# An announced back-edge: a branch hint for TensorE's loop over the experts of a streaming-encoder trunk

## The chip, the cores and the metric

The kernel runs on 1 core of one Trainium2 chip. The metric is the device time of one execution in microseconds. Before the change it was 1464.45 us, the median of 3 runs (1463.34 to 1464.57).

## The reference

Two layers work on 272 rows (16 meta tokens and 256 frames) of width 1024. Each layer has a mixer (four retention heads, and four latent-attention heads) and a feed-forward part, both behind an RMS norm. The feed-forward part of layer 0 is a dense SwiGLU. That of layer 1 sends each row to 2 of 8 experts, and its loop is what the change touches:

```
def swiglu(h, w_gate, w_up, w_down):
    return (jax.nn.silu(h @ w_gate) * (h @ w_up)) @ w_down

def moe_swiglu(h, router_w, w_gate, w_up, w_down):
    logits = (h @ router_w).astype(jnp.float32)
    top_val, top_idx = lax.top_k(logits, TOP_K)
    gates = jax.nn.softmax(top_val, axis=-1)
    ...
    out = jnp.zeros_like(h)
    for e in range(N_EXPERTS):
        out = out + gate_dense[..., e:e + 1] * swiglu(h, w_gate[e], w_up[e], w_down[e])
    return out
```

Here the width is 1024, the hidden width D_FF is 3584, N_EXPERTS is 8 and TOP_K is 2. All is float32. A last RMS norm gives the output, without the meta tokens.

## The kernel before

The first part, straight-line code on every engine, is layer 0 and the attention of layer 1; it ends with the routing at about 526 us. The second part, to 1441 us, is the experts, one pass for each. A pass gathers up to 96 rows of its expert, in three tiles of 32. TensorE (PE) first forms gate and up for four groups of 224 hidden columns per quarter (`up`, 32 units of weights of 896 KB), and then the product with the down weights (`down`, 16 units of 1024 or 512 KB). A unit is one DMA of weights into `moe_ring`, a ring of 12 places in SBUF.

- SyncE (SP) runs a loop of its own over the experts (`load_round`, line 419). For each unit it waits until TensorE has counted the unit that lay in the same place as used (`w_used`), which is the one 12 units earlier, and starts the DMA (line 431).
- TensorE waits in `arrival` (line 964) for a unit's DMA (`slot_in`), then multiplies. Every float32 product of the source is recorded as two matmuls and two weight loads, all at line 597, in the helper `mm`. The weight loads have a queue of their own, PEld, whose sequencer is called PEldq; the branch of the loop is recorded there.
- ScalarE and VectorE (line 1341, line 1747) have loops of their own for the activation, the product and the transposes. GpSimd, unrolled, gathers the rows of the pass after (line 547), and adds the results of a finished pass to rows in HBM (line 556).

The number of passes is read from a register at run time. With these inputs it is 8: the loop runs 7 times, and the last pass is a second copy of the code behind it (`expert(last, last=True)`), since it ends differently. Nothing but semaphores ties the engines' loops together. The loop of TensorE is closed by a compare-and-branch that goes back to the top 6 times and falls through once.

The order of the work is the order in which the code is written; there is no scheduler.

Of the kernel before, what the change touches and what calls it, by code (L numbers as in the profile page):

```python
# [165 lines left out]
def build(nc, stream, h0, gains, router_w, fnorm, consts, out):  # L166
    with ExitStack() as ctx:
# [417 lines left out]
        def _(pe):  # L585
# [463 lines left out]
            gather_first()  # L1049
            pe.wait_ge(rounds_ready, 1)  # L1050
            last = pe.value_load(rounds_sb[0:1, 1:2], min_val=EXPERTS - 1, max_val=PASSES - 1)
            with pe.Fori(0, last) as it:
                expert(it)
            expert(last, last=True)

# [829 lines left out]
```

## Time and profile before

| | |
|---|---|
| median of 3 runs | 1464.45 us |
| the profiled execution's own time | 1454.37 us |
| its span, first to last instruction | 1452.6 us |
| TensorE busy | 1397.5 us, 96% of the span |
| VectorE, ScalarE, GpSimd busy | 32%, 24%, 6% |
| mean granted TensorE clock | 0.985 of full speed |
| DMA | 445.62 MB, 307 GB/s over the span; some 390 GB/s among the experts |

The profile divides the span into 40 slices of 36.3 us; a digit is the busy share in tenths. The experts are the slices from the fifteenth on. The chain of waits follows the work that ended last back from the end. "Issue" in it is time in which the engine waited for nothing that the profile shows: no semaphore and no transfer. Registers, branches and semaphore instructions are not counted as busy, but the records of one source line do list them.

### The profile page before, as it was taken

The numbers are of one execution on the slowest core, as the hardware profiler recorded it, in microseconds if no ns is written. First come the engines' busy times: TensorE is split into PE (matmuls) and PEld (weight loads), VectorE is DVE, ScalarE is ACT, GpSimd is POOL, SyncE is SP. The second block draws the span as 40 slices with busy tenths as digits, with TensorE's granted clock in tenths as the row PEclk, the third lists the DMA queues.
The fourth block names the chain that finished last, engine by engine and source line by source line (L and its number), as shares of the span: only waits on it lengthen the run. The fifth ranks groups of instructions, "written<-read, shape, count | busy, mean of one in ns | idle before, by whom it ended". The sixth has DMA issues, their size and how long they took to land.

```text
span 1452.6 us, 34987 instructions
## 1 busy us (share of the span) xinstructions
PE 1397.5 (96%) x15514; PEld 877.0 (60%) x15514; DVE 460.6 (32%) x799; ACT 346.4 (24%) x601; POOL 84.1 (6%) x113
## 2 busy tenths in 40 slices
PE   9999999999999999989989989998998998999997
PEld 8889999999998963444573343352353343344344
DVE  7757777777785721101101100100100100110111
ACT  7666433333577430000000000000000000000001
POOL 1000000000000032010010010001001001001000
PEclk9999999999999999999999999999999999999999
DMA  9306544444333489999999999999999999999992
GB/s 367 122 35 257 190 176 176 175 175 176 123 124 135 169 327 418 417 389 404 411 359 392 413 399 344 414 407 342 411 407 343 405 413 346 395 407 392 418 419 83
DMA packets 74379, 445.62 MB, mean 307 GB/s; under 512 B 9212, under 2 KB 12240, under 8 KB 53104
## 3 DMA queue, kind: packets, MB, share of 16 engines
q1 hardware_dynamic: 67824, 433.04, 75.4%
q0 software_dynamic: 5536, 8.77, 2.3%
q8 instruction: 138, 2.26, 0.6%
q10 hardware_dynamic: 864, 1.40, 0.3%
q14 instruction: 17, 0.14, 0.0%
HBM read 438.20 MB, written 6.33 MB: 306 GB/s over the span
## 4 chain that ended last, share of the span: by engine, by line
PE 92%; issue 3%; DVE 2%; ACT 2%; DMA 1%; ACTq 0%; DVEq 0%
PE bank L597 90%; DMA hT<-h 1%; DVE w_lo L1388 1%; PE bank L601 0%; PE bank L695 0%; ACT w_hi L1066 0%; ACT scratch L1121 0%; DVE nmx L1473 0%; PE bank L701 0%; ACT scratch L1143 0%; PE bank L1035 0%; ACT scratch L1144 0%; ACT L1203 0%; DVE parts L1402 0%; DVE sq L1466 0%
## 5 line engine op out<-in xcount | busy, mean ns | idle before, releaser
L597 PE MATMUL bank<-moe_ring,hT 128*32 128x448 f32 x6144 | 589.9, 547 | 34.3 <-issue 33.5
L597 PEld LDWEIGHTS bank<-moe_ring,hT 128*32 128x32 f32 x6144 | 198.1, 111 | 423.0 <-issue 422.6
L597 PE MATMUL bank<-parts,w_hi 128*128 128x272 f32 (+1 forms) x2240 | 427.5, 289 | 2.2 <-DVE parts L1402 1.8
L597 PEld LDWEIGHTS bank<-parts,w_hi 128*128 128x128 f32 x2240 | 352.0, 188 | 5.7 <-issue 4.3
L597 PE MATMUL bank<-parts,w_lo 128*128 128x272 f32 (+1 forms) x1120 | 321.4, 287 | 0.0
L597 PE MATMUL bank<-moe_ring,scratch 128*32 128x256 f32 x5376 | 292.0, 379 | 0.0
L1711 DVE SCALAR_TENSOR_TENSOR hT<-bank,slot_norm,scratch 128x224 f32<-128x224 f32 x96 | 40.6, 423 | 791.6 <-ACT scratch L1294 791.6
L597 PEld LDWEIGHTS bank<-moe_ring,scratch 128*32 128x32 f32 x5376 | 181.6, 110 | 111.2 <-issue 4.1
L597 PEld LDWEIGHTS bank<-parts,w_lo 128*128 128x128 f32 x1120 | 210.9, 188 | 0.2
L1294 ACT ACTIVATE scratch<-bank,norm_now 128x224 f32<-128x224 f32 x96 | 43.0, 448 | 577.7 <-PE bank L597 577.7
L1388 DVE TENSOR_TENSOR w_lo<-ring,w_hi 128x2048 fp32r<-128x2048 f32 x68 | 154.6, 2287 | 41.0 <-ACT w_hi L1066 40.9
L1066 ACT ACTIVATE w_hi<-ring 128x2048 fp32r<-128x2048 f32 x68 | 129.6, 1912 | 90.1 <-PE bank L597 90.0
L1304 ACT ACTIVATE scratch<-bank,slot_gate 128x256 f32<-128x256 f32 x21 | 9.5, 474 | 244.7 <-PE bank L597 244.7
L1616 DVE TENSOR_TENSOR hT<-hT,bank 128x272 f32<-128x272 f32 x112 | 48.6, 435 | 20.9 <-PE bank L597 19.8
L547 POOL DMA_INDIRECT scratch<-hn_rows,row_of x24 | 24.9, 1038 | 517.0 <-DVE hT L1721 496.4
L556 POOL DMA_INDIRECT acc_rows<-scratch,row_of x21 | 33.5, 1593 | 208.9 <-ACT scratch L1304 204.6
L1714 DVE STREAM_TRANSPOSE scratch<-hT 128x224 f32<-128x224 f32 x96 | 39.5, 411 | 3.3
L597 PE MATMUL bank<-scratch 128*128 128x256 f32 (+5 forms) x176 | 30.4, 339 | 3.4 <-ACT scratch L1121 3.2
L597 PEld LDWEIGHTS bank<-scratch 128*128 128x128 f32 (+1 forms) x176 | 25.4, 183 | 8.9 <-ACT scratch L1121 3.6
L473 POOL MEMSET scratch<- 128x768 f32 x1 | 0.7, 740 | 486.2 <-ACT scratch L1256 486.2
L1121 ACT ACTIVATE scratch<-bank 128x272 f32<-128x272 f32 (+2 forms) x60 | 23.3, 433 | 9.1 <-PE bank L597 6.9
L1244 ACT ACTIVATE parts<-scratch 128x544 fp32r<-128x544 f32 x14 | 9.2, 659 | 58.8 <-DVE scratch L1631 58.8
(200 smaller groups left out, 501.6 us busy)
## 6 DMA issues: line engine op xcount, KB each, us to landing
moe_ring<-stream SPq DMA_DIRECT2D x256, 896.0 KB, 7.0
moe_ring<-stream SPq DMA_DIRECT2D x96, 1024.0 KB, 7.7
ring<-stream SPq DMA_DIRECT2D x68, 1024.0 KB, 4.9
moe_ring<-stream SPq DMA_DIRECT2D x32, 512.0 KB, 7.1
ring<-stream SPq DMA_DIRECT2D x4, 512.0 KB, 9.5
ring<-stream SPq DMA_DIRECT2D x2, 976.0 KB, 4.8
ring<-stream SPq DMA_DIRECT2D x2, 768.0 KB, 10.2
hT<-h ACTq DMA_DIRECT2D x4, 272.0 KB, 7.8
```

The lines of the kernel that those rows point to most:

```text
L547: pool.indirect_dma_start(out=x_rows[:, s, :], out_offset=None, in_=hn_quarters, in_offset=bass.IndirectOffsetOnAxis(ap=row_of[:, s, n:n + ...
L556: pool.indirect_dma_start(out=acc_quarters, out_offset=bass.IndirectOffsetOnAxis(ap=row_of[:, s, n:n + 1], axis=0), in_=ye[:, s, :], in_of ...
L597: return release(nc.tensor.matmul(dst, lhsT, rhs, start=start, stop=stop), inc)
L1066: A(w_hi[:, n % HSLOTS, :], slot(UNIT_OF[n]), ACT.Copy).then_inc(split_hi, 1)
L1121: A(dst[:, first_of(name, layer):], src(name, rows, cols), ACT.Copy).then_inc(out_free, 1)
L1244: A(ad_hi[c % 2], a_dense, ACT.Copy).then_inc(a_hi_ready, 1)
L1294: A(sil_moe[:, s, :], bank[UP_BANKS[g][s]][:, 0:FQ], ACT.Silu, scale=norm_now[:, s:s + 1]).then_inc(e_silu, 1)
L1304: A(ye[:, s, :], bank[DOWN_BANKS[s]][:, 0:256], ACT.Copy, scale=slot_gate[:, it, s:s + 1]).then_inc(ye_ready, 1)
L1388: V.tensor_tensor(w_lo[:, n % HSLOTS, :], slot(UNIT_OF[n]), w_hi[:, n % HSLOTS, :].bitcast(F32), ALU.subtract).then_inc(split_lo, 1)
L1616: V.tensor_tensor(hT[:, d, :], hT[:, d, :], bank[4 + d % 4][:, 0:L], ALU.add).then_inc(h_added, 1)
L1711: V.scalar_tensor_tensor(out=a_moe[:, s, :], in0=bank[UP_BANKS[g][s]][:, FQ:2 * FQ], scalar=slot_norm[:, it, s:s + 1], in1=sil_moe[:, s, : ...
L1714: V.transpose(ht[:, g, s, :], a_moe[:, s, :]).then_inc(ht_ready, 1)
```

## The change

TensorE's loop is opened by the general form of the loop for one engine, with the option that marks the top of the body as the place of a hint for the closing branch. The registers, bounds and body are the same.

```
-            with pe.Fori(0, last) as it:
+            with nc.Fori(0, last, engines=[pe.engine], hint_back_edge=True) as it:
                 expert(it)
             expert(last, last=True)
```

On TensorE, where the loop begins (ahead of the first matmuls of the first pass), the program before and after differ in this place alone. L1052 is the loop, L1051 the reading of the number of passes, L964 the first wait for a unit of weights:

```order
@@ -2377,4 +2377,5 @@
 L1051 ISA x2
 L1052 UNCONDITIONAL_BRANCH
+L1052 BRANCH_PREFETCH_HINT
 L1052 ISA
 L964 ISA
```

One instruction is new. It stands behind the branch that enters the loop, so inside the body, and is executed at the top of each of the 7 passes of the loop. Nothing else moves, and the other four engines' programs are the same.

## Rows read from the trace of the kernel before

**Rows 1.** The page: busy time by engine, and slices.

```profile
PE 1397.5 (96%) x15514; PEld 877.0 (60%) x15514; DVE 460.6 (32%) x799; ACT 346.4 (24%) x601; POOL 84.1 (6%) x113
...
DMA  9306544444333489999999999999999999999992
```

**Rows 2.** Chain of waits, 550 to 1453 us: start us, us, what (all issue pieces over 1 us).

```profile
634.80 6.07 issue
640.86 110.44 PE bank L597 x1439
751.31 5.23 issue
...
866.83 5.63 issue
...
982.82 5.14 issue
...
1098.59 5.18 issue
...
1214.52 6.26 issue
1220.78 215.67 PE bank L597 x2824
```

**Rows 3.** Records of line 1052 (the loop), all: ns min/median/max; then around three pass ends.

```profile
L1052 PEldq COMPARE_BRANCH  x7: 76/6653/7352, 633.4 to 1329.7; - x7
...
L1052 PEldq COMPARE_BRANCH  x1: 7167/7167/7167, 633.4 to 633.4; - x1
L1052 PEldq FUSED_REGOPS  x1: 53/53/53, 640.7 to 640.7; - x1
...
L1052 PEldq COMPARE_BRANCH  x1: 76/76/76, 1329.7 to 1329.7; - x1
```

**Rows 4.** Records of the lines of ScalarE's and VectorE's loops.

```profile
L1341 ACTq COMPARE_BRANCH  x7: 40/45/54, 635.1 to 1331.3; - x7
...
L1747 DVEq COMPARE_BRANCH  x7: 50/56/73, 600.1 to 1296.4; - x7
```

**Rows 5.** DMA queues between 751.3 and 756.5 us, and between 1330.9 and 1336 us.

```profile
q8 instruction: 2, 0.03, 4.3%
...
q8 instruction: 1, 0.02, 1.2%
```

**Rows 6.** Busy time in stretches: passes 1, 2 and 7.

```profile
core 0: us, PE busy (x) PEld busy (x) DVE busy (x) ACT busy (x) POOL busy (x), PEclk, DMA share, GB/s
526.20:634.80 108.60, 108.60 (x1440) 48.45 (x1440) 10.44 (x28) 7.52 (x17) 19.96 (x35) 1.00 0.98 396
640.86:751.31 110.45, 110.44 (x1440) 64.67 (x1440) 10.39 (x27) 6.11 (x14) 3.12 (x3) 0.99 1.01 399
...
1220.78:1330.88 110.10, 110.10 (x1440) 44.51 (x1444) 11.89 (x33) 5.89 (x14) 3.18 (x3) 0.98 0.98 386
```

**Rows 7.** The same view: 3 us behind a gap, behind the last boundary.

```profile
1220.80:1223.80 3.00, 3.00 (x20) 0.83 (x24) 0.00 (x0) 0.00 (x0) 0.00 (x0) 0.50 0.87 189
1331.00:1334.00 3.00, 3.00 (x40) 0.97 (x34) 0.00 (x0) 0.89 (x4) 2.58 (x2) 1.00 1.01 412
```

**Rows 8.** DMA from 640.86 to 1220.78 us (five whole periods).

```profile
DMA packets 37737, 226.05 MB, mean 390 GB/s; under 512 B 4497, under 2 KB 6424, under 8 KB 29987
...
q8 instruction: 70, 1.15, 0.8%
```

**Rows 9.** DMA from 561 to 631 us, and from 1330.9 to 1346 us.

```profile
DMA packets 4857, 29.28 MB, mean 418 GB/s; under 512 B 666, under 2 KB 670, under 8 KB 3311
...
DMA packets 1253, 5.65 MB, mean 374 GB/s; under 512 B 139, under 2 KB 523, under 8 KB 1250
```

**Rows 10.** Weight loads' time to landing, line 431: 561 to 631; 1103.8 to 1214; 1340 to 1343 us.

```profile
DMA to landing us min/median/max: 11.2/12.3/13.3
...
DMA to landing us min/median/max: 5.0/7.1/9.7
...
moe_ring<-stream SPq DMA_DIRECT2D x2, 896.0 KB, 9.7
```

**Rows 11.** Records of line 597: first and last start of the up and down matmuls.

```profile
L597 PE MATMUL bank<-moe_ring,hT x6144: 537/539/956, 526.2 to 1402.7; 128*32 128x448 f32 x199
L597 PE MATMUL bank<-moe_ring,scratch x5376: 379/379/404, 598.3 to 1440.3; 128*32 128x256 f32 x200
```

**Rows 12.** Who waited for whom, SP's queue, whole span.

```profile
SPq L431 <- PE bank L597: 693.7, 372, 10.1
```

## The prediction, made before the changed kernel had run

> **What bounds the kernel now.** Read the busy time first. TensorE is busy for 96% of the span, the others for at most 32% [rows 1], so only TensorE's time and its gaps can matter much. DMA has the digit 9 in nearly every slice among the experts, so it is the second suspect. Next, the chain of waits from 550 us on. It is TensorE's line 597 but for six pieces called "issue": 6.07, 5.23, 5.63, 5.14, 5.18 and 6.26 us, together 33.51 us [rows 2]. They lie 116 to 117 us apart, one at the end of each of the first six passes. The seventh pass ends at 1330.88 us inside a piece that runs from 1220.78 us for 215.67 us without a gap [rows 2].
>
> The records of the loop's line tell what the gaps are. The closing branch of TensorE runs 7 times with a median of 6653 ns and a maximum of 7352 ns, but the last, which falls through, takes 76 ns [rows 3]. The first is issued at 633.4 us, some 1.4 us before the matmuls already queued run out at 634.80 us, and 1.4 + 6.07 is about its 7.17 us plus the few instructions behind it. So the whole gap is the taken branch, less 1.4 us that queued matmuls cover. The taken branches of ScalarE and VectorE, whose loops go round as often, have medians of 45 and 56 ns [rows 4]; being taken is thus not what costs. What differs is the length of the body: a pass of TensorE has 1440 matmuls and 1440 weight loads [rows 6]. And two instruction fetches fall into the gap from 751.3 to 756.5 us, where the last boundary has one in as long a stretch [rows 5]. The branch waits for the code at the top of the body to be fetched anew.
>
> **What the change removes.** If the hint has the code there by the time of the branch, the branch falls to the order of 76 ns, which the 1.4 us of queued matmuls hide. The last boundary shows just that for a branch that goes on to code already there. That removes 33.51 us.
>
> Behind each gap there is a second cost. [...] Pass 1, which began at full clock, takes 108.60 us, passes 2 and 7 take 110.45 and 110.10 [rows 6]. Passes 2 to 7, each the time between its gaps in the chain, sum to 1330.88 - 640.86 less the five gaps between (27.44) = 662.58 us; six times 108.60 is 651.60; so 10.98 us. Without the idle stretch ahead of it, the clock has no reason to fall: nothing is idle at the seventh boundary and it stays at 1.00. Together 44.5 us.
>
> **What it adds.** One hint at the top of 7 passes. The nearest row is another instruction that the sequencer handles alone at the same place, 53 ns [rows 3]; its bounds are 76 ns (the branch) and nothing. Seven make at most 0.5 us, and six stand in the 1.4 us that queued matmuls cover; the first stands ahead of the loop's first arrival, where TensorE waits for rows anyway. I take 0. Were that cover gone, it would be 0.4 us.
>
> [...]
>
> **What is late next: the weights.** Each gap also gives the DMA time to catch up. Five periods moved 226.05 MB [rows 8], 45.21 MB each. Where transfers queue up (561 to 631 us), the rate is 418 GB/s [rows 9], so a pass asks for 108.2 us of DMA. At a boundary the gathers and added rows lower the rate: 5.65 MB took 15.1 us, 374 GB/s, where 418 would need 13.5, so 1.6 us more [rows 9]. DMA then needs 109.8 us for a pass, and TensorE without gaps 108.6: the ring loses 1.2 us per pass, 8.4 us in seven passes. Its reserve is as follows. An up unit takes (598.3 - 526.2)/32 = 2.25 us [rows 11], a place is free 11 units before its next content is needed, so 24.8 us. In pass 1 a load lands 12.3 us after its issue [rows 10], behind gaps 7.1 us; at the seventh boundary, which had no gap, the time rises to 9.7 us, about 3 more. 24.8 - 12.3 - 8.4 - 3 leaves 1.1 us. SP waits for TensorE's releases through 693.7 us [rows 12], so at present it is TensorE that sets the pace. The weights are then only just in time; I add 2 us for waits in the last passes. The bounds are nothing (the ring holds), and with 410 GB/s as the sustained rate 110.3 + 1.6 - 108.6 = 3.3 us per pass, 23 us in seven, 13.6 more than the 9.5 us that are spare ahead of it.
>
> **The sum.** The profiled execution took 1454.37 us, with 1452.6 us of span and 1.8 around it. 1454.37 - 33.5 - 11.0 + 2 = 1411.9 us. The median of the runs shown lies 10.1 us above the profiled one (0.7%); the difference is not explained by this trace, and I carry it over unchanged: 1464.45 - 42.5 = 1422 us.
>
> **Rivals.** *The stall is only shortened.* Two fetches lie in a gap [rows 5]: perhaps the top block and the one behind it. If the hint brings the first alone, the second is asked for when the branch is taken. Between nothing and the whole gap would remain; taking half, 2.8 us per boundary, the kernel keeps 16.8 us of gap and, as far as the clock still falls, up to 11 us. That gives 1464.45 - 16.7 = 1448 with the lower clock and 1437 without. A DMA-bound end of the passes (the 13.6 us above, instead of 2) gives 1434. Together I call this the half case, about 1441. For it: the two fetches; against it: the code behind the top is also what a hint that works would let the fetcher run on to, while the head's matmuls are running.
>
> *The hint does nothing.* It is given at the top of the body, 2880 instructions before the branch it speaks of. [...] The time is 1464.45 to 1464.9 us: no change. [...]
>
> *Slower: the seventh pass.* The hint is executed in pass 7 too, whose branch falls through. If the fetcher then holds the top of the loop instead of the code behind the branch, the 76 ns of the last branch [rows 3] become a stall like the six, a gap of 5.6 us and a slow start of 1.8 us. That alone cannot make the kernel slower as long as a single taken branch gains as much; it decides only where the taken branches gain nothing, for instance because a second block still has to come after the branch and takes as long. Then 1464.45 + 7.4 + 0.5 = 1472 us. [...] In the forecast case the same miss would cost 7.4 of 44.5 us, which the range has to hold.
>
> **How the numbers follow.** Forecast 0.60 (1422 us; its own range 1414 to 1432, from no wait for weights and gaps in the timed runs somewhat longer than in the profiled one, to a miss at the seventh pass and a few us of waiting). Half case 0.20 (1441). Nothing 0.12 (1464.5). Slower 0.08 (1472). The last two hold 0.20 and are left out: 1413 to 1456. A difference of 0.2%, about 3 us, is what a measurement of this kernel can tell from none. Faster: 0.60 + 0.20 and a little of the nothing case, 0.81; same: 0.10; slower: 0.09.
>
> **What would show it.** In the records of the loop's line, seven branches at some 0.1 us instead of six at 6 to 7 us; no issue pieces over 1 us in the chain of waits; every pass 108.6 us long with the granted clock at 1.00 from its start; TensorE's first matmul of a pass right behind the last of the one before. The weights: landing times that rise from pass to pass towards 20 us, and, where they are late, TensorE waiting for transfers in passes 5 to 8. Wrong would be: branches as long as before (nothing), branches of 2 to 5 us (half), a seventh branch over 1 us (the miss at the exit), or passes over 110 us without a gap (DMA bound, and the 44.5 us not reached).

## The result, and the profile after

The changed kernel takes 1454.64 us (median of 4 runs, 1453.54 to 1456.91) against 1464.51 us before (4 runs, 1463.34 to 1466.68). The ratio is 0.9933, 95% interval 0.9915 to 0.9951. It is faster, but by 0.7%, 10 us, and not by the 42 us that were forecast. The stated range of 1413 to 1456 us holds it at its very edge only, and neither the forecast (1422) nor the half case (1441) is near it.

The profiled execution took 1455.57 us, with a span of 1453.8. The gaps between passes are still there. In the chain of waits (start us, us, what) the three pieces called issue in this excerpt answer to the first, the second and the sixth of [rows 2]:

```profile
606.27 29.60 PE bank L597 x544
635.88 4.59 issue
640.47 81.05 PE bank L597 x891
...
751.99 3.71 issue
...
1215.54 4.13 issue
```

The six long pieces are 4.59, 3.71, 4.31, 4.34, 4.12 and 4.13 us, together 25.2 instead of 33.5. The records of the loop's line (count, ns min/median/max) say the same of the branch, beside [rows 3]:

```profile
L1052 PEldq BRANCH_PREFETCH_HINT  x7: 31/36/55, 524.5 to 1219.4; - x7
...
L1052 PEldq COMPARE_BRANCH  x7: 88/5288/5655, 634.5 to 1330.4; - x7
```

The hint is executed seven times and costs 36 ns (the median). Its records, and those of the register operation beside it (50 ns), stand on PEldq alone. A taken branch takes 5.3 us where it took 6.7. It is shorter by 1.4 us, not gone. The DMA queues in the gap from 751.99 to 755.7 us show what went, beside the first line of [rows 5]:

```profile
q8 instruction: 1, 0.02, 1.5%
```

One code fetch instead of two. Over the execution that queue has 133 fetches instead of 138. The granted clock falls to 0.50 behind a gap as before; the first 3 us behind the last gap, beside [rows 7]:

```profile
1219.70:1222.70 3.00, 3.00 (x20) 0.81 (x24) 0.00 (x0) 0.00 (x0) 1.25 (x1) 0.50 1.08 329
```

And the passes are longer than in the profile of before on which the forecast rests. Passes 1, 2 and 7, beside [rows 6] (us, TensorE busy with its count, then the other engines, the granted clock, DMA):

```profile
526.26:635.88 109.62, 109.50 (x1440) 54.49 (x1440) 10.46 (x28) 7.57 (x17) 20.04 (x36) 1.00 0.97 393
640.47:751.99 111.52, 111.29 (x1440) 76.50 (x1440) 10.39 (x27) 6.12 (x14) 3.96 (x4) 0.98 1.01 398
1219.67:1331.10 111.43, 111.24 (x1431) 53.78 (x1435) 11.90 (x33) 5.37 (x12) 4.47 (x4) 0.98 0.98 382
```

Each is 1.0 to 1.3 us longer than its fellow. Compared profile with profile, the change made nothing faster (span 1453.8 against 1452.6), while the timed runs say 10 us. That had to be cleared up first.

### The profile page after: what moved, and what is told of

The parts are those of the page before. It is cut to its first block, busy times and chain, and to the rows that moved or that the text cites. A ratio compares the mean times of both kernels' runs of the same rounds, so it can differ in the third digit from the quotient of the medians.

```text
span 1453.8 us, 34994 instructions
## 1 busy us (share of the span) xinstructions
PE 1405.7 (97%) x15514; PEld 983.5 (68%) x15514; DVE 460.9 (32%) x799; ACT 346.6 (24%) x601; POOL 83.3 (6%) x113
## 4 chain that ended last, share of the span: by engine, by line
PE 92%; issue 2%; DVE 2%; ACT 2%; DMA 1%; ACTq 0%; DVEq 0%
PE bank L597 91%; DMA hT<-h 1%; DVE w_lo L1388 1%; PE bank L601 0%; PE bank L695 0%; ACT w_hi L1066 0%; ACT scratch L1121 0%; DVE nmx L1473 0%; PE bank L701 0%; ACT scratch L1143 0%; PE bank L1035 0%; ACT scratch L1144 0%; ACT L1203 0%; DVE parts L1402 0%; DVE sq L1466 0%
## 5 line engine op out<-in xcount | busy, mean ns | idle before, releaser
L597 PE MATMUL bank<-moe_ring,hT 128*32 128x448 f32 x6144 | 591.7, 548 | 26.0 <-issue 25.2
L597 PEld LDWEIGHTS bank<-moe_ring,hT 128*32 128x32 f32 x6144 | 241.3, 111 | 372.9 <-issue 321.0
L597 PE MATMUL bank<-moe_ring,scratch 128*32 128x256 f32 x5376 | 298.9, 379 | 1.3
L597 PEld LDWEIGHTS bank<-moe_ring,scratch 128*32 128x32 f32 x5376 | 245.0, 110 | 55.8 <-issue 12.8
L556 POOL DMA_INDIRECT acc_rows<-scratch,row_of x21 | 33.5, 1594 | 216.5 <-ACT scratch L1304 212.2
```

The costliest lines, as they stand in the source:

```text
L556: pool.indirect_dma_start(out=acc_quarters, out_offset=bass.IndirectOffsetOnAxis(ap=row_of[:, s, n:n + 1], axis=0), in_=ye[:, s, :], in_of ...
L597: return release(nc.tensor.matmul(dst, lhsT, rhs, start=start, stop=stop), inc)
```

## The experiments

The theories and experiments count code in blocks of 256 instructions, with one code fetch for each block. The unrolled kernel below bears the size out: from 700 to 1253 us it has 57 fetches of 16 KB on the instruction queue for 7267 matmuls and 7263 weight loads, 255 for each fetch, and 257 with the 27 other instructions of a pass. So do the heads at 168 and 160, between which the branch's time goes from 5.3 to 0.37 us. A place is an instruction's number in its block, from 0 to 255. The head is the first instruction of the loop. The closing branch stands 91 places behind it, counted round the block (90 without the hint), 11 or 12 blocks on. Three theories stood at the start. **A**: the hint steers only one fetch, the one that is made when the sequencer enters the block of code that holds the closing branch; so the place of the branch in its block decides, and here that place is bad. **B**: the hint is given too early, at the top of a body of 2900 instructions. **C**: the hint does nothing, and the code being shifted by one instruction did it all. Runs were made in three groups, each on one chip with runs of the kernel before beside it, so across groups the ratio to before is what can be compared.

### The kernel before once more, and a NOP for the hint

The first is the kernel before, unchanged. The second:

```
             with pe.Fori(0, last) as it:
+                pe.nop()
                 expert(it)
```

> The kernel before, once more, to see in which part its profiled execution (1454.37 us) differs from its timed ones (1464.5 us). Theory A (the place of the branch in a block of code decides): six branches of 6 to 7.4 us in every execution and a span near 1453 or, if the timed ones are really slower, 1463 with the extra 10 us visible as longer gaps or slower stretches. Theory B (the hint is forgotten or too early) and theory C (the hint does nothing, the shift by one instruction does all): the same; this run is the base for the others.

> No hint; an instruction without effect stands at the top of the body where the hint stood, so all code behind it lies where it lay with the hint. Theory C: as the changed kernel, branches of 5.0 to 5.7 us, one code fetch in the gap, 0.7% faster than before, and the 1 us longer down phase of each pass. Theory A: two fetches in the gap and branches of 6 to 7.4 us as before; if the down phase is 1 us longer here too, that part belongs to the place of the code and not to the hint, and the time is 6 to 8 us above before's. Theory B: as theory A.

Measured: 1464.22 us for the kernel before (ratio 1.0000, 0.999 to 1.001) and 1464.8 us with the NOP (1.0004, 0.9994 to 1.0014). First the records of the loop's line in the first, then in the second, and behind each its fetches in the whole execution:

```profile
L1052 PEldq COMPARE_BRANCH  x7: 76/6817/7007, 634.8 to 1339.8; - x7
...
q8 instruction: 138, 2.26, 0.7%
```

```profile
L1052 PEldq COMPARE_BRANCH  x7: 83/6842/7207, 634.2 to 1339.5; - x7
...
q8 instruction: 138, 2.26, 0.6%
```

Six taken branches of 6.5 to 7.2 us with 138 fetches: the code is shifted as by the hint and nothing changes. (The NOP has no record of its own. What the trace shows in its place is the register operation at the top of the body split in two, so that a pass has one record more than before, as it has with the hint.) Theory C falls. The hint itself takes the second fetch away.

This profile of before took 1464.89 us, as the timed runs do. Its chain of waits shows where the earlier one (1454.37 us) was quicker:

```profile
526.61 79.25 PE bank L597 x890
...
605.87 0.64 PE bank L597 x5
...
606.59 29.73 PE bank L597 x545
636.32 5.76 issue
```

Some 79 us into the pass, in the down phase, the matmuls stumble: the piece of five and what lies around it. Pass 1 takes 636.32 - 526.61 = 109.71 us against 108.60 in [rows 6]. The same stumble stands in the changed kernel's pass (640.47 + 81.05 above) and in none of the passes of the earlier profile. The first six passes sum to 668.6 us here (the times between the gaps) and to 661.1 there, so 7.5 of the 10.5 us between the two spans. About 1 us of each pass is the stumble; the rest isn't told apart here. The gaps are the same, 33.4 and 33.5 us. The forecast thus rested on an execution that was unusual in its down phases, and the right comparison is 1463.1 with 1453.8 us of span: 8.2 us of gap and 1.1 us of the rest.

### The head of the loop put at a place of our choice

```
-            with nc.Fori(0, last, engines=[pe.engine], hint_back_edge=True) as it:
+            with nc.Fori(0, last, engines=[pe.engine], hint_back_edge=True,
+                         head_slot={pe.engine: 109}) as it:
```

The second kernel is the same without `hint_back_edge=True`. The body is 2908 instructions long with the hint, 2907 without.

> The changed kernel with the loop's first instruction placed at instruction 109 of a block of 256. The body of TensorE has 2908 instructions, 11 blocks and 92, so the closing branch is then instruction 200 of its block, some 5 us of down phase behind the block's start. Theory A (the hint steers only the one fetch that is made when the block of the branch is entered, and in the changed kernel that is at the branch itself): the branch falls under 1 us, no gaps, full clock, 40 us less than before less what late weights take, some 1424 us. Theory B: branches still 5 us or more. Theory C: as B.

> The kernel before with the loop's first instruction at instruction 109 of a block, without a hint. Theory A: the sequential fetch is long over when the branch comes, so one fetch stands in the gap and the branch takes 5 to 5.7 us; some 8 us faster than before. Theory B: the same. Theory C (place alone decides): as fast as the kernel with the hint at the same place.

Measured: with the hint 1418.93 us (1418.58 to 1420.92), ratio 0.9686 (0.967 to 0.9702). Without it 1454.82 us, ratio 0.9932 (0.9914 to 0.995), the same as the changed kernel. The records of the loop's line with the hint, and the fetches (the eighth branch is the one that jumps over the padding into the loop):

```profile
L1052 PEldq COMPARE_BRANCH  x8: 88/455/467, 524.3 to 1291.2; - x8
...
q8 instruction: 128, 2.10, 0.6%
```

No taken branch is over 0.47 us. In the chain of waits the matmuls run through from one pass into the next, as here into pass 8, until a gap of another kind:

```profile
1263.02 32.55 PE bank L597 x571
1295.57 2.19 issue
1297.76 105.04 PE bank L597 x1352
```

The stretches behind the first and the sixth boundary have a granted clock of 1.00, and 40 or more matmuls where 20 ran before at 0.50:

```profile
635.00:638.00 3.00, 3.00 (x44) 1.78 (x39) 0.00 (x0) 1.57 (x5) 1.65 (x1) 1.00 1.02 421
1182.50:1185.50 3.00, 3.00 (x40) 1.61 (x36) 0.00 (x0) 1.44 (x5) 2.03 (x2) 1.00 1.01 421
```

Without the hint, at the same place:

```profile
L1052 PEldq COMPARE_BRANCH  x8: 83/5130/6088, 524.8 to 1328.7; - x8
...
q8 instruction: 133, 2.18, 0.6%
```

Theory B falls: the hint at the top of 2908 instructions works fully. Theory A holds at both ends. With the branch deep in its block, the sequential fetch made on entering it is over, so that the unhinted branch waits for one fetch alone, 5.1 to 6.1 us; at the natural place it shares the wait with the sequential one, 6.8 us. The hinted branch at the natural place saves just that.

The fetches can be seen in the two profiles. Both kernels issue the closing branch of pass 1 at 634.4 to 634.7 us. Between 632 and 633.4 us, ahead of it, each has one fetch on the instruction queue, here with the hint:

```profile
q8 instruction: 1, 0.02, 4.9%
```

With the hint there is none from there to 638 us. Without it there is a second one inside the gap, between 638 and 639 us, since the first was the block behind.

The gap of 2.19 us is the price of the hint where the branch is not taken. The unhinted kernel leaves the loop at 1328.7 us, and its chain runs on through that place without a gap:

```profile
1300.43 39.72 PE bank L597 x647
```

### How the place counts

The same hinted kernel with other heads. The first three:

> Hint as in the changed kernel, loop's first instruction at 0 of a block, so the closing branch (91 instructions on, mod 256) is instruction 91 of its block. Theory A in numbers: in the down phase TensorE's sequencer goes through a block's 256 instructions in 7.0 us, 27 ns each; entering the branch's block starts the fetch of the target, and the branch waits for what is left of 5.3 us. At 91 that is 5.3 - 2.5 = 2.8 us, gap about 1.4 us, 6 x 3.9 us less gap than without a hint at the block's start; some 1430 to 1437 us. Rival (all or nothing: a fetch begun before the branch is either in time or is made again): 5 us or more as in the changed kernel, 1454 us.

> The same with the head at 192, so the branch is instruction 27 of its block. Theory A: 5.3 - 0.7 = 4.6 us a branch, 3.2 us of gap, some 1449 us. The head's block has only 64 instructions left behind the head, 3 us of up phase, so a second wait for the block behind it can come on top. Rival: as the changed kernel.

> The same with the head at 64, so the branch is instruction 155 of its block: 155 x 27 ns = 4.2 us of cover in the block, and 1.4 us of matmuls queued ahead. Theory A: branch 1.1 us or less, no gap in TensorE, as with the head at 109. Where the branch falls through for the last time, the block behind it has not been fetched; 100 instructions of the last copy's up phase, 4.7 us, lie ahead of it here and 55, 2.6 us, with the head at 109, whose last pass has a gap of 2.19 us. Here that gap should be about nothing, so some 2 us under the 1418.93 us of the head at 109. Rival (the gap in the last pass has another cause): it stays 2.2 us, and the time is that of the head at 109.

And two whose heads are eight instructions apart:

> Hint with the head at 168, where the branch is instruction 3 of its block. The code fetches of the changed kernel, compared with those of the heads at 109 and 0, put its head at about 165 to 177. Theory A: the same as the changed kernel, branches of 5.0 to 5.7 us, one fetch in the gap, 1453 to 1457 us. If the changed kernel's branch lay deep in a block and the hint worked badly for another reason, this would differ from it.

> Hint with the head at 160, eight instructions earlier, so the branch is instruction 251, in the block before. Theory A: the target's fetch begins 6.8 us ahead of the branch, the branch takes about 0.5 us and no gap stands at the first six boundaries. The head's block then has 96 instructions left, 4.5 us of up phase, for the fetch of the block behind it, which is near its 5.3 us: a gap up to 1 us may stand some 5 us into a pass. The last branch falls through with 4 instructions left in the block: a gap of 4 us or so in the last pass, against 2.2 with the head at 109. Together 1420 to 1428 us. Rival (place matters only smoothly, a few instructions can change nothing): 1454 us as at 168.

The records of the loop's line for the heads at 168, 192, 0, 64 and 160, one fence each, in the order of the branch's place in its block (3, 27, 91, 155, 251):

```profile
L1052 PEldq COMPARE_BRANCH  x8: 88/5207/5417, 524.4 to 1329.7; - x8
```

```profile
L1052 PEldq COMPARE_BRANCH  x8: 88/4350/5172, 524.4 to 1331.9; - x8
```

```profile
L1052 PEldq COMPARE_BRANCH  x8: 88/2988/3472, 524.6 to 1310.5; - x8
```

```profile
L1052 PEldq COMPARE_BRANCH  x8: 88/1361/1552, 524.2 to 1294.0; - x8
```

```profile
L1052 PEldq COMPARE_BRANCH  x8: 88/364/378, 524.5 to 1295.1; - x8
```

Of the eight branches of a kernel six are taken at a pass's end; the table has the median of these six, each read by itself. The place in the changed kernel is inferred from its fetches, by comparison with the heads at 109 and 0.

| head at | branch at | its time, us | device time, us | ratio to before |
|---|---|---|---|---|
| changed kernel | about 0 to 12 | 5.3 | 1454.64 | 0.9933 (0.9915 to 0.9951) |
| 168 | 3 | 5.3 | 1455.24 | 0.9953 (0.9937 to 0.997) |
| 192 | 27 | 4.8 | 1457.26 | 0.9962 (0.9948 to 0.9976) |
| 0 | 91 | 3.2 | 1432.61 | 0.9782 (0.9766 to 0.9798) |
| 64 | 155 | 1.4 | 1421.19 | 0.9708 (0.9692 to 0.9724) |
| 109 | 200 | 0.46 | 1418.93 | 0.9686 (0.967 to 0.9702) |
| 160 | 251 | 0.37 | 1426.98 | 0.9759 (0.9743 to 0.9776) |

From place 3 to 155 the branch shortens by 3.9 us, 25 ns for each instruction, against the 27 ns at which the sequencer goes through the down phase (the unrolled kernel has four fetches in the 28 us from 718 to 746 us, 7.0 us for 256 instructions). So a wait of 5.3 us runs from the moment the block is entered, and the branch pays the rest. The fetch itself moves with it. In the changed kernel's first gap its transfer lies between 637.5 and 639 us, at least 3 us behind the branch issued at 634.5. With the branch at places 91, 155 and 251 it lies between 635.3 and 636.7, between 632.8 and 634.2, and between 630.4 and 631.8 us, while the branch is issued at 634.6, 634.0 and 634.2. Counted back from the branch at 27 ns a place, the block is entered at about 634.3, 632.1, 629.8 and 627.4 us, and the transfer lies at least 3.0 us behind that in all four. "All or nothing" falls, as does "a few instructions can change nothing": between the heads at 168 and 160, eight instructions apart, lie 28 us, since the branch moves into the block before.

Two misses of these forecasts are telling. At 192 the time was 8 us over the 1449 that theory A gave, though the branch is as long as it said. The chain of waits has a second gap behind every one of the six boundaries, 0.4 to 0.8 us and once 3.01 us, here at the start of pass 3:

```profile
752.51 2.48 issue
754.99 3.21 PE bank L597 x30
758.20 3.01 issue
761.21 76.97 PE bank L597 x864
```

After 30 recorded matmuls the 64 instructions left of the head's block are used up, and the next block, asked for at the jump, is not there. So the head's block has to be long enough too. With the head at 160 it has 96 instructions left, and the forecast of a short slip there comes true. Some 5 us into each pass, here between 639 and 641 us, 21 matmuls are recorded where the head at 109 has 28, though the chain of waits shows no gap. First the head at 160, then at 109:

```profile
639.00:641.00 2.00, 1.99 (x21) 0.66 (x17) 0.00 (x0) 0.00 (x0) 1.70 (x2) 1.00 1.00 399
639.00:641.00 2.00, 2.00 (x28) 0.89 (x24) 0.00 (x0) 0.00 (x0) 1.70 (x2) 1.00 0.98 397
```

At 64 the gap of the last pass was expected to vanish and was 1.02 us, half of the 2.19 at 109; at 160, with four instructions left behind the branch, it was 4.51 us. The pieces of the chains of waits, at 64 and then at 160:

```profile
1300.21 1.02 issue
```

```profile
1296.70 4.51 issue
```

That is the order theory A gives (more code left in the branch's block, less gap), with 0.5 and 1.0 us more than worked out. The kernel at 64 has moreover a fraction of a microsecond of gap at each boundary, and ends some 2 us behind the head at 109 and not 2 us ahead of it.

### No loop at all

```
-            with pe.Fori(0, last) as it:
-                expert(it)
-            expert(last, last=True)
+            for it in range(EXPERTS - 1):
+                expert(it)
+            expert(EXPERTS - 1, last=True)
```

> TensorE's loop written out as seven copies, no branch and no hint (what a second round of passes would need is left out of TensorE's code; these inputs have none). It is the bound for what any hint can give. Theory A: no gap at any boundary, as with the head at 109 less its 2.2 us in the last pass: 1416 to 1418 us. If the weights could not keep up (the other reserve of the forecast), TensorE would wait for transfers in the last passes and the time would be 1420 to 1432 us. If the 1 us of slower matmuls some 79 us into each pass belongs to the loop (its last copy doesn't have it), it goes too: 1409 to 1412 us.

Measured: 1416.07 us (1415.77 to 1416.94), ratio 0.9672 (0.9656 to 0.9688). It is the bound, and the hint at 109 is 2.9 us from it; the intervals of the two ratios overlap. The profiled executions are 4.0 us apart (spans of 1415.1 and 1419.1 us): the gap of 2.19 us, and in that execution a stretch of 3.4 us at a granted clock of 0.50 behind it. TensorE waits for no transfer here or at 109. The landing times of the weight loads (line 431) with the head at 109, first in 561 to 631 us, then in 1200 to 1280 us, beside [rows 10]:

```profile
DMA to landing us min/median/max: 12.1/13.0/13.9
...
DMA to landing us min/median/max: 14.4/15.9/16.8
```

They rise by 3 us over the passes, where 8.4 (and 3 more for the boundaries) were forecast, and stay far from 24.8. The stumble some 79 us into the passes is in the unrolled kernel too, so it does not belong to the loop.

### The stumble

In the down phase a unit of weights is awaited twice, once for each half; the stumble begins at a weight load that carries such a second wait. Two kernels leave the second one out:

```
-                        w = arrival(("d", g, f // 2)).rearrange("p (f n) -> p f n", n=D)
+                        key = ("d", g, f // 2)
+                        w = (moe_unit(MOE_POS[key]) if f % 2 else arrival(key)).rearrange("p (f n) -> p f n", n=D)
```

> Hint with the head at 109, and in the down phase TensorE waits once for each unit of weights instead of once for each of the two halves of it (the second wait is for the same count of the same semaphore, and is carried by a weight load, so no instruction goes). In every pass but the last the matmuls lose 1.0 us at the half whose weight load carries such a second wait, some 79 us into the pass. If the second wait is the cause, the 1.0 us goes in 7 passes: 1412 us against 1418.93. If not (something that other engines do at that time), it stays and the time is 1418 to 1420.

> The kernel before with that second wait left out, no hint, code where it was. Wait as the cause: 1457 us, 7 under before, close to the profiled execution of before that lacked the loss (1454.37). Other cause: 1464 as before.

Measured: with the hint 1418.29 us (1417.84 to 1419.57; ratio 0.9698, 0.9682 to 0.9714) against 1418.93 with the wait, and without the hint 1463.29 us (ratio 1.0002, 0.9992 to 1.0011). The chain with the hint still shows it, here in the second pass:

```profile
714.29 0.64 PE bank L597 x6
```

The wait is not the cause. What it is stays open. It comes in each of the first seven passes and never in the last, in every profile but the first of before; where the chain has no piece of its own for it, the pass has the same length. It stands 79.3 to 79.9 us into pass 1 whether the head is at 0, 64, 109, 160, 168 or 192, so the bounds of the blocks of code don't place it. An untested candidate is the gather for the next pass (line 547). In the second profile of before GpSimd starts the last piece of it within 0.3 us of the first late weight load, in each of the seven passes, and the last pass has no gather. But the first profile has the gather at the same place and no stumble, so the gather alone doesn't make it. No run takes it out.

## Why the prediction was wrong

The step that failed is the first of "what the change removes": "If the hint has the code there by the time of the branch, the branch falls to the order of 76 ns." I gave this 0.60, with the place of the branch in its block in none of the cases. The runs put in its place: the fetch of the target starts when the branch's block is entered, lasts 5.3 us, and in this build the branch comes at the very start of the block, so it waits for nearly all of it. What the hint saved is the sequential fetch beside it, 1.4 us a boundary and 8.2 us in six. That the stated range just holds 1454.64 us is luck: of the cases kept in it, none came to more than 1448 us when worked out.

- *What bounds the kernel*: right. The gap is the taken branch, the branch is a fetch of code, 1.4 us of it covered by queued matmuls. The two fetches in the gap [rows 5] were the clue that I read wrongly. The rival took them for the top block and the one behind it; they are the next block in order, useless here, and the top block. (A slip without weight: the gaps lie 115.5 to 116.5 us apart, not 116 to 117.) The unhinted kernel with the branch at 200, with one fetch in its gap, tells them apart.
- *The size of the whole term*: right. With the branch hidden, 1464.45 - 42.5 = 1422 us was forecast and 1418.93 measured at the head at 109. The 33.5 us of gaps went whole, and the slow clock behind them with them; a new gap of 2.19 us came at the exit.
- *What the hint costs*: 36 ns, seven times; the size was right. It is hidden only where the branch is. In the changed kernel it is executed behind the branch, at 640.2 us inside the gap that ends at 640.47, so the cover that the prediction counted on was gone and the hint lengthens each gap by up to 0.1 us.
- *The weights late next*: too pessimistic. With the head at 109 the ring lost 3 us up to the seventh pass, where 8.4 and 3 more were forecast, and the 2 us for waits weren't due.
- *The half case*: it had the sign and a partial gain, but another reason (the second block behind the jump) and a gain more than twice the measured one (23 us against 10, and 2.8 us of gap a boundary against 1.4). That reason is real where the head's block is short, as the head at 192 shows; in the changed kernel it made no gap.
- *The hint does nothing*: the measurement decides against it. Given 2908 instructions ahead of its branch, it still works: with the head at 109 a hinted branch to code 11 blocks back took 0.46 us, and one without the hint 5.1 to 6.1 us. In the changed kernel, too, each of the six gaps has one fetch where it had two.
- *Slower by the seventh pass*: the mechanism exists, at 1.0 to 4.5 us where the branch lies deep, but it costs nothing in the changed kernel, whose chain has no gap behind the seventh pass: nearly the whole block still lies ahead of the sequencer behind the branch.
- *The profile as a base*: the 10.1 us between the profiled execution and the median were carried over unexplained. Some 7 us of them are the stumble, absent from that one execution; the rest isn't explained. It did no harm to the sum, since I took differences; it would have hidden the gain from anyone who compared the two profiled spans.

## What to carry to other kernels

For a loop whose body is so long that its top has to be fetched again (here 2908 instructions), a hint on the closing branch is worth a whole stall per pass, here some 7.6 us with the slower clock behind it (45.6 us in six), but only if the branch stands late enough in its block of 256 instructions that a fetch fits ahead of it (5.3 us; 200 of 256 did, 3 did not) and the head early enough in its own (64 instructions left of it were too few, and 96 still cost a slip in each pass). The head at 109, which left room on both sides, was the fastest of those tried, if only just ahead of 64. Fix the place of the loop's head when you set the hint; left to chance, eight instructions decided over 28 us. And take a second profile of the base before explaining a change smaller than the spread between its profiled and its timed executions.

## What the runs showed of the hardware

- A taken branch to code that has to be fetched: 6.8 us where a sequential fetch has just been started, 5.3 us where it is over, 0.37 to 0.46 us where the hinted fetch is complete. A branch of TensorE that falls through: 76 to 88 ns. Those that close the loops of ScalarE and VectorE, six of seven of them taken: 45 and 56 ns (medians).
- Behind nearly every gap of 3.7 to 6.3 us on TensorE the granted clock is 0.50 for 3 us or more; without the gap it stayed at 1.00 through the same place. One gap of 3.90 us (head at 109, no hint, before pass 3) was followed by the full clock, as the line below shows. With the head at 0, the gaps of 2.00, 2.33 and 2.31 us were followed by 0.50 and those of 1.84, 1.82 and 1.81 us by 1.00.

```profile
757.30:760.00 2.70, 2.70 (x32) 1.01 (x36) 0.00 (x0) 0.00 (x0) 1.42 (x1) 1.00 1.08 341
```

- A hinted branch that is not taken costs later, when its block ends: 4.51, 2.19 and 1.02 us with 4, 55 and 100 instructions left behind it.
